# Adaptive-norm products of the first sub-layer on TensorE column tiles, and unread matmuls in TensorE's waits of two attention stages

**Profile.** One profiled execution on the slowest core, in us unless ns is written; L12 is line 12 of the kernel. 1 busy time (PEld: TensorE's weight loads), 2 busy tenths in 40 slices (PEclk: granted clock), 3 DMA queues, 4 the chain that ended last, 5 costly groups with the idle time before them and its releaser, 6 DMA issues.

```text
span 1854.0 us, 21538 instructions
## 1 busy us (share of the span) xinstructions
PE 1634.7 (88%) x7558; PEld 1035.8 (56%) x7559; DVE 751.5 (41%) x860; ACT 618.3 (33%) x870; POOL 344.8 (19%) x196
## 2 busy tenths in 40 slices
PE   2986979997994979988889998988999898899896
PEld 2754758886883664333356664434666443588342
DVE  5168446664107241010065553006555300788102
ACT  1322434442005422111155452115455211676211
POOL 0457048881887000000000000000000000000000
PEclk9985989998996779999999999999999999999999
DMA  9946078784672128999986665998666599999896
GB/s 350 354 146 215 1 260 265 254 263 150 212 242 89 46 91 287 374 375 372 373 277 226 210 230 193 371 374 282 230 225 208 193 369 375 354 346 344 291 376 230
DMA packets 349644, 483.10 MB, mean 261 GB/s; under 512 B 16549, under 2 KB 303735, under 8 KB 349559
## 3 DMA queue, kind: packets, MB, share of 16 engines
q1 hardware_dynamic: 330560, 433.51, 67.9%
q0 software_dynamic: 10368, 37.75, 6.0%
q10 hardware_dynamic: 8631, 10.64, 1.7%
HBM read 480.77 MB, written 4.22 MB: 262 GB/s over the span
## 4 chain that ended last, share of the span: by engine, by line
PE 58%; SPq 18%; DVE 8%; issue 5%; DMA 5%; ACT 4%; ACTq 2%; POOL 0%; DVEq 0%; POOLq 0%
SPq L517 12%; PE ps L1005 6%; SPq L511 6%; PE ps L660 5%; PE ps L996 4%; PE ps L1046 4%; PE ps L998 4%; PE ps L997 4%; PE ps L651 3%; PE ps L1036 3%; PE ps L1037 2%; PE ps L816 2%; PE ps L1038 2%; PE ps L818 2%; PE ps L817 2%
## 5 line engine op out<-in xcount | busy, mean ns | idle before, releaser
L1005 PE MATMUL ps<-ring,ada_bg 128*64 128x512 f32 (+1 forms) x1344 | 273.7, 609 | 26.0 <-DMA ring<-in_moe_w_up 15.1
L1823 DVE TENSOR_TENSOR w_lo<-ring,w_hi 128x2048 fp32r<-128x2048 f32 x108 | 247.1, 2291 | 115.5 <-ACT w_hi L1380 115.4
L1838 DVE TENSOR_TENSOR ada_bg<-ps,g_silu 128x128 f32<-128x128 f32 (+1 forms) x98 | 26.7, 272 | 521.2 <-ACT g_silu L1397 521.2
L1380 ACT ACTIVATE w_hi<-ring 128x2048 fp32r<-128x2048 f32 x108 | 206.2, 1913 | 70.1 <-PE ps L998 70.1
L1046 PE MATMUL ps<-ring,ada_bg 128*64 128x512 f32 (+1 forms) x672 | 161.2, 599 | 21.7 <-DMA ring<-in_moe_w_down 17.2
L1005 PEld LDWEIGHTS ps<-ring,ada_bg 128*64 128x64 f32 (+1 forms) x1344 | 72.4, 129 | 169.2 <-issue 131.1
L1388 ACT ACTIVATE ada_bg<-ps 128x512 f32<-128x512 f32 x98 | 57.9, 591 | 279.9 <-PE ps L1005 279.9
L577 POOL TENSOR_TENSOR ada_bg<-ada_bg,ada_w 128x1024 f32<-128x1024 f32 x50 | 149.2, 2984 | 3.9
L996 PE MATMUL ps<-w_hi,x_hi 128*128 128x512 f32 x336 | 137.0, 408 | 3.7 <-DVE w_lo L1823 3.6
L1022 PEld LDWEIGHTS ps<-k_fold,ada_bg 128*128 128x128 f32 x784 | 96.9, 191 | 63.1 <-issue 52.7
L997 PE MATMUL ps<-w_hi,x_lo 128*128 128x512 f32 x336 | 131.8, 392 | 0.0
(11 more groups left out here) (289 smaller groups left out, 2452.5 us busy)
## 6 DMA issues: line engine op xcount, KB each, us to landing
ring<-in_moe_w_gate SPq DMA_DIRECT2D x192, 512.0 KB, 8.3
ring<-in_moe_w_up SPq DMA_DIRECT2D x192, 512.0 KB, 9.3
ring<-in_moe_w_down SPq DMA_DIRECT2D x192, 512.0 KB, 7.7
ada_w<-in_ada_w POOLq DMA_DIRECT2D x72, 512.0 KB, 4.4
ring_extra<-in_moe_w_gate SPq DMA_DIRECT2D x32, 512.0 KB, 4.9
ring_extra<-in_moe_w_up SPq DMA_DIRECT2D x32, 512.0 KB, 7.1
ring_extra<-in_moe_w_down SPq DMA_DIRECT2D x32, 512.0 KB, 8.2
ring<-in_ada_w SPq DMA_DIRECT2D x24, 512.0 KB, 10.3
```

The costliest lines, as they stand in the source:

```text
L1005: last = mm(ps[row:row + w, c, :], x_raw[:, k, 0:w], m_slot(units[t])[:, q], start=(k < tiles), stop=(k >= KT - tiles))
L1380: do(w_hi[t][:], m_slot(i)[:], ACT.Copy).then_inc(m_w_hi, 1)
L1823: v.tensor_tensor(w_lo[t][:], m_slot(i)[:], w_hi[t][:].bitcast(F32), ALU.subtract).then_inc(m_w_lo, 1)
```

**Old kernel.**

- median of three runs: 1870.39 us (1864.3 to 1872.66)
- the profiled execution's own time / its span: 1855.63 us / 1854.0 us
- busy share of the span: TensorE 88%, VectorE 41%, ScalarE 33%, GpSimd 19%
- first projection begins: 46.84 us
- even stage's heads, first scores to last values: 145.28 to 204.4 us
- odd stage's heads, first scores to output projection: 553.66 to 633.11 us
- granted clock, 20 to 110 us: 1.00
- granted clock, 110 to 120 / 120 to 130 / 130 to 140 us: 0.53 / 0.96 / 0.89
- granted clock, 140 to 180 us / 190 to 230 us: 0.50 / 1.00
- granted clock, 560 to 590 / 590 to 600 / 600 to 620 / 620 to 630 us: 0.50 to 0.58 / 0.76 / 0.50 to 0.54 / 1.00

**Reference program.**

```python
def ada_modulation(c, w, b):           # c (1, 1024), w (1024, 3072)
    m = jax.nn.silu(c) @ w + b
    shift, scale, gate = jnp.split(m, 3, axis=-1)
    return shift, scale, gate

for layer in range(DEPTH):             # DEPTH = 2
    shift, scale, gate = ada_modulation(c, ada_mix_w[layer], ada_mix_b[layer])
    h = modulate(rmsnorm(x, mix_pre_g[layer]), shift, scale)
    y = even_mixer(h, ...) if layer % 2 == 0 else odd_mixer(h, ...)
    x = x + gate[:, None, :] * rmsnorm(y, mix_post_g[layer])
    shift, scale, gate = ada_modulation(c, ada_ffn_w[layer], ada_ffn_b[layer])
    h = modulate(rmsnorm(x, ffn_pre_g[layer]), shift, scale)
    y = swiglu(h, ...) if layer % 2 == 0 else moe(h, ...)
    x = x + gate[:, None, :] * rmsnorm(y, ffn_post_g[layer])
```

**Modification.** The first sub-layer's modulation products move from VectorE to TensorE: the stationary operand is the condition's SiLU repeated over 32 columns, the moving operand a half row of a weight unit, and the four products of a unit go to four 32-row strips of one PSUM bank. VectorE copies the bank to `ada_row`, and a 0/1 selector picks and sums the strips in the matmuls that before multiplied by ones. In addition, `keep_clock` issues matmuls of the identity with a constant of 384 columns into a PSUM bank that nobody reads: 3 ahead of the even stage's first scores, 4 in each of its first three steps, 6 in each of the seven steps of the differential heads, and 4 at the first stick-breaking pair.

```diff
--- before.py
+++ after.py
@@ -83,6 +83,8 @@
     c["strict01"] = (c["strict"] == 0).astype(f32)
     c["iota"] = np.broadcast_to(np.arange(S, dtype=f32), (P, S)).copy()
     c["fold"] = np.concatenate([(k % w == np.arange(w)[None, :]) for w in (P // 2, P // 4)], 1).astype(f32)
+
+    c["ada_sel"] = np.concatenate([np.broadcast_to(k % 64 == 32 * half, (P, P)) for half in range(2)], 1).astype(f32)
 
     half = ROPE // 2
     freqs = (f32(10000.0) ** (-np.arange(half, dtype=f32) / f32(half))).astype(f32)
@@ -159,6 +161,9 @@
 
     lat_sq, lat_v = (y_sb[:, c, :].rearrange("p (i t) -> p i t", i=4) for c in range(2))
     lat_t, lat_r = (xn[:, c, :].rearrange("p (i t) -> p i t", i=4) for c in range(2))
+    ada_row = [ada_fg[:, a:a + 512] for a in (0, 512, 2 * D)]
+    ada_sel = ada_fg[:, 2 * D + 512:2 * D + 768].rearrange("p (h m) -> p h m", h=2)
+    c_rep = ada_fg[:, 2 * D + 768:3 * D].rearrange("p (k m) -> p k m", k=KT)
     rope_t = ada_fg[:, 0:8 * S].rearrange("p (h t) -> p h t", h=8)
     bias = sb("bias", [P, 8, TRI], scope=at)
     bias_w = sb("bias_w", [33, 8], scope=at)
@@ -196,7 +201,8 @@
 
     ps = ctx.enter_context(nc.psum_tensor("ps", [P, 8, 512], F32))
 
-    MOD_BANK, GATE_BANK, XT_BANK = (0, 5, 1, 5), (6, 6, 2, 6), (4, 0, 4, 0)
+    MOD_BANK, GATE_BANK, XT_BANK = (3, 5, 1, 5), (6, 6, 2, 6), (4, 0, 4, 0)
+    ROW_BANK = (3, 0, 0)
     bias_row = nc.dram_tensor("bias_row", (2, 8, TRI), F32, kind="Internal").ap()
     bias_dram = nc.dram_tensor("bias_dram", (2, 8, P, TRI), F32, kind="Internal").ap()
 
@@ -205,7 +211,8 @@
     consts_in, x_in, rows_in = sem("consts_in"), sem("x_in"), sem("rows_in")
     c_ready = sem("c_ready")
     ada_unit_used, even_unit_used, odd_unit_used = sem("ada_unit_used"), sem("even_unit_used"), sem("odd_unit_used")
-    ada_fg_ready, ada_bg_step, ada_bg_ready = sem("ada_fg_ready"), sem("ada_bg_step"), sem("ada_bg_ready")
+    ada_bg_step, ada_bg_ready = sem("ada_bg_step"), sem("ada_bg_ready")
+    c_rep_ready, ada_row_ps, ada_row_sb = sem("c_rep_ready"), sem("ada_row_ps"), sem("ada_row_sb")
     ada_bg_in = [sem(f"ada_bg_in{i}") for i in range(2)]
     mod_ps, mod_used, mod_ready, gate_ps, gate_sb = (sem(n) for n in ("mod_ps", "mod_used", "mod_ready", "gate_ps", "gate_sb"))
     c_in, early_in, ada_multiplied = sem("c_in"), sem("early_in"), sem("ada_multiplied")
@@ -348,7 +355,7 @@
         dve.wait_ge(rs_done, rs_count["dve"])
 
 
-    EARLY_LOADS = [(k_ident[:], A["ident"]), (k_ones[:], A["ones"]), (ada_b_col[:], A["ada_b_cols"]), (pre_col[:], A["pre_cols"])]
+    EARLY_LOADS = [(k_ident[:], A["ident"]), (k_ones[:], A["ones"]), (ada_b_col[:], A["ada_b_cols"]), (pre_col[:], A["pre_cols"]), (ada_sel, A["ada_sel"].rearrange("p (h m) -> p h m", h=2))]
     CONST_LOADS = []
     for name, dst in (("neg_suffix", k_neg_suffix), ("neg_ones", k_neg_ones),
                       ("before", k_before), ("causal", k_causal), ("strict", k_strict), ("strict01", k_strict01),
@@ -595,30 +602,49 @@
             pe.sem_inc(s, CREDIT)
         pe.sem_inc(scat_ps, 2)
 
+        def ada_rows(n, u):
+
+            g, kp = u // 4, u % 4
+            un = Unit(n)
+            un.wait(pe)
+            for i in range(2):
+                for half in range(2):
+                    row = 64 * i + 32 * half
+                    last = mm(ps[row:row + 32, ROW_BANK[g], :], c_rep[:, 2 * kp + i, :],
+                              un.slot[:, i * D + half * 512:i * D + (half + 1) * 512], start=(kp == 0), stop=(kp == 3))
+            last.then_inc(ada_unit_used, 1)
+            if kp == 3:
+                pe.wait_ge(ada_unit_used, u + 1)
+                pe.sem_inc(ada_row_ps, 1)
+
         def shift_scale(m):
 
-            if m > 0:
-                pe.wait_ge(ada_bg_ready, m)
-            acc = ada_fg if m == 0 else ada_bg
+            if m == 0:
+                pe.wait_ge(ada_row_sb, 2)
+                for j in range(16):
+                    row = ada_row[j // KT][:, (j % 4) * P:(j % 4 + 1) * P]
+                    last = mm(ps[:, MOD_BANK[0], j:j + 1], row, ada_sel[:, (j % KT) // 4, 0:1], start=True, stop=True)
+                last.then_inc(mod_ps, 1)
+                pe.sem_inc(mod_used, 1)
+                return
+            pe.wait_ge(ada_bg_ready, m)
             for j in range(16):
-                if m == 0 and j % KT == 0:
-                    pe.wait_ge(ada_fg_ready, j // KT + 1)
-                last = mm(ps[:, MOD_BANK[m], j:j + 1], acc[:, j * P:(j + 1) * P], k_ones[:, 0:1], start=True, stop=True)
+                last = mm(ps[:, MOD_BANK[m], j:j + 1], ada_bg[:, j * P:(j + 1) * P], k_ones[:, 0:1], start=True, stop=True)
             last.then_inc(mod_ps, 1)
+
+        def gate(m):
+
             if m == 0:
-                pe.sem_inc(mod_used, 1)
-
-        def gate(m):
-
-            acc = ada_fg if m == 0 else ada_bg
-            if m == 0:
-                pe.wait_ge(ada_fg_ready, 3)
+                pe.wait_ge(ada_row_sb, 3)
+                for n in range(2):
+                    last = mm(ps[:, GATE_BANK[0] + n, :], ada_sel[:, n, :], ada_row[2], start=True, stop=True)
+                last.then_inc(gate_ps, 1)
+                return
             for n in range(2):
-                last = mm(ps[:, GATE_BANK[m] + n, :], k_ones[:], acc[:, 2 * D + n * 512:2 * D + (n + 1) * 512], start=True, stop=True)
+                last = mm(ps[:, GATE_BANK[m] + n, :], k_ones[:], ada_bg[:, 2 * D + n * 512:2 * D + (n + 1) * 512], start=True, stop=True)
             last.then_inc(gate_ps, 1)
-            if m > 0:
-                pe.wait_ge(gate_ps, m + 1)
-                pe.sem_inc(mod_used, 1)
+            pe.wait_ge(gate_ps, m + 1)
+            pe.sem_inc(mod_used, 1)
 
         def modulation(m):
             shift_scale(m)
@@ -666,7 +692,12 @@
         for v in range(2):
             last = mm(ps[0:8, 1 + v, 0:TRI], bias_w[:], bias_hot[:, v, :], start=True, stop=True)
         last.then_inc(bias_ps, 1)
+        pe.wait_ge(c_rep_ready, 1)
+        for u in range(6):
+            ada_rows(u, u)
         transposes(0)
+        for u in range(6, ADA_UNITS):
+            ada_rows(u, u)
         shift_scale(0)
 
         pe.wait_ge(bias_sb, 1)
@@ -694,6 +725,8 @@
                 mm(ps[:, 2, 0:S], k_ones[:], lat_sq[:, 1, :], start=False, stop=True)
                 mm(ps[:, 2, S:2 * S], k_ones[:], lat_sq[:, 2, :], start=True, stop=True).then_inc(lat_ps, 1)
             features(EVEN_IN0 + 2 + i, 4 + i).then_inc(even_unit_used, 1)
+        for i in range(4):
+            ada_rows(GATE0 + i, ADA_UNITS + i)
 
         wq = Unit(EVEN_UP0)
         wq.wait(pe)
@@ -761,9 +795,15 @@
 
         first_head = [0]
 
+        def keep_clock(n, bank):
+            for _ in range(n):
+                mm(ps[:, bank, 0:TRI], k_ident[:], k_causal[:], start=True, stop=True)
+
+        pe.wait_ge(rot_ps, 1)
+        pe.wait_ge(rope_ready, 1)
+        keep_clock(3, 7)
         pe.wait_ge(proj_dve, 6)
         pe.wait_ge(proj_act, 6)
-        pe.wait_ge(rope_ready, 1)
 
         def even_maps(i):
             if i < DIL_H:
@@ -775,6 +815,8 @@
         for i in range(H0 + 3):
             if i < H0:
                 softmax_head(i, even_maps(i), 1)
+            if i <= 2:
+                keep_clock(4, 7)
             if 2 <= i < H0 + 2:
                 transpose_head(i - 2, 2)
             if i >= 3:
@@ -890,6 +932,9 @@
             i = H0 + j
             if j < DIFF_H:
                 softmax_head(i, [(qT[64 * m:64 * m + HD, j, :], kT[64 * m:64 * m + HD, j, :]) for m in range(2)], 2)
+            if j >= 3:
+                pe.wait_ge(o_sb, i - 4)
+            keep_clock(6, 6 + (i - 3) % 2)
             if 2 <= j < DIFF_H + 2:
                 transpose_head(i - 2, 4)
             if j >= 3:
@@ -1146,6 +1192,7 @@
                 do(ada_bg[:, g * D:(g + 1) * D] if k == 0 else w, w, ACT.Copy, scale=c_silu[:, k:k + 1]).then_inc(ada_multiplied, 1)
 
         act.wait_ge(c_in, 16)
+        do(c_rep, c_col[:].unsqueeze(2).to_broadcast([P, KT, 32]), ACT.Silu).then_inc(c_rep_ready, 1)
         do(c_silu[:], c_col[:], ACT.Silu).then_inc(c_ready, 1)
         for dst, src in CONST_LOADS:
             act.dma_start(dst, src).then_inc(consts_in, 16)
@@ -1493,31 +1540,13 @@
             last.then_inc(hT_dve, 1)
 
 
-        dve.wait_ge(c_ready, 1)
-        def ada(n, u):
-
-            g, kp = u // 4, u % 4
-            un = Unit(n)
-            un.wait(dve)
-            acc = ada_fg[:, g * D:(g + 1) * D]
-            for i in range(2):
-                k = 2 * kp + i
-                w = un.slot[:, i * D:(i + 1) * D]
-                if k == 0:
-                    ins = v.tensor_scalar(acc, w, c_silu[:, k:k + 1], None, ALU.mult)
-                else:
-                    ins = v.scalar_tensor_tensor(out=acc, in0=w, scalar=c_silu[:, k:k + 1], in1=acc, op0=ALU.mult, op1=ALU.add)
-                if i == 0:
-                    chain.link(ins)
-            ins.then_inc(ada_unit_used, 1)
-            dve.wait_ge(ada_unit_used, u + 1)
```

(19 more changed lines are left out.)

**Effect.** The edit cost 0.61% of the run time.

The change made the kernel slower: 1874.99 us (median of 20 runs, 1863.03 to 1886.03) against 1862.40 us of the kernel before, timed beside it (20 runs, 1851.29 to 1874.89). The ratio is 1.0061, 95% interval [1.004, 1.0082]. The profiled execution took 1867.62 us, its span is 1865.9 us.

A forecast was written before the change was run, and what follows sets the result against it. Where the change acts, three limits were said to alternate. The first stage gave zero plus 1 to 2 us, the odd stage net 5 to 6 us, in all about 7 us: 1863 us, range 1849 to 1875.

The forecast's parts named there:

- what the unread matmuls cost in the odd stage: Differential heads: extra matmuls ahead of the second head and of the last head's values cost 4 us.
- what the clock returns: Odd stage: a kept clock returns 8 us in stick-breaking and 1.5 us in the output projection.
- The first stage: Up to the even output projection: 2.5 - 4.5 + 4.4 - 2, so zero, plus 1 to 2 us for clock.
- an earlier start of the heads: Even stage: 10.48 us of VectorE products disappear before the first attention, but only about 4.4 us is saved.
- the gate's products: Before the query projection: 16 products of 512 columns on TensorE cost about 4.5 us if four column tiles overlap.
- a little for the clock: First stage: 1 to 2 us gained from a higher clock when GpSimd stops.
- What the prediction expected of VectorE beside GpSimd: Even stage: until GpSimd ends at about 181 us, a head's normalisation takes 4.27 us instead of 0.55.
- The first term: Kernel start: with products on TensorE, two of eight units remain behind the transposes; first projection 2.5 us earlier.
- A clock that the unread matmuls don't hold: At the unread matmuls: they last longer than the waits they fill, making the kernel slower.

**Why the prediction was wrong.**

The forecast was 1863 us, 7 us faster than 1870; measured were 1874.99 against 1862.40 us, 0.61% slower. The direction was wrong; that 1874.99 us still lies just inside the stated range of 1849 to 1875 is no merit of the argument.

**Main cause.** The unread matmuls, products of constants that only keep TensorE busy, come six to a step of the differential heads. In steps 0 and 1 they stand ahead of the next head's scores, in step 6 ahead of the last head's values, and the chain waits for both. With these 18 matmuls cut to one column, and everything else of the change kept, instruction for instruction, the kernel took 1.0002 times the time of the kernel before [0.9975, 1.0029], where the whole change takes 1.0061 [1.004, 1.0082]. With all 42 of these heads cut it was 1.0009 [0.9985, 1.0033], so the 24 that stand in waits cost nothing that can be measured.

**The step that failed: what the unread matmuls cost in the odd stage.** The prediction put 4 us on them, for the time that they take in front of the second head and of the last values. The differential heads took 35.10 us before and 43.27 with the change, 8.2 us more. In front of the second head's scores they made its work on VectorE start 2.1 us later, with VectorE idle for 2.07 us. Behind the last transposes, 5.65 us instead of 3.14 went by to the first stick-breaking scores, 2.5 us more: the six took 4.04 us, and the head's own products gave part of it back: at a granted clock of 1.00 instead of 0.55, its values of 256 columns took 0.60 and 0.59 us instead of 1.06 and 1.00. So far the 4 us were about right. The other 3.6 us are a term that the prediction put at nothing: VectorE's chain from the second head to the last normalisation took 31.6 us instead of 28.1. The later start met GpSimd's operations in another phase: one normalisation took 4.31 us instead of 2.66, the last one 4.47 instead of 2.83, while the operations that add biases and take maxima took the same, 1.0 and 1.1 us. With the 18 matmuls present this chain took 31.6 to 34.1 us in three kernels, without them 26.2 to 29.9 in eight; that it is the phase that lengthens it is read from these rows, no run varied it alone. With the matmuls only in the waits, the heads took 36.2 to 36.7 us in three kernels.

**The term beside it: what the clock returns.** 8 us were forecast for stick-breaking and 1.5 for the output projection. Both were the author's estimates, which no run shows. They rest on rows of the kernel before: TensorE waited about 6 us per head for VectorE, with the clock at 0.50 to 0.58 from 560 to 590 us; from 596 to 619 us TensorE was the limit, and a product took 1.22 us, against 0.70 once the clock had risen to 1.00; and the output projection took 29.4 us against 27.8 of the even one. What the runs showed is less. Stick-breaking took 42.30 us instead of 44.35. One profile is a weak witness here: over five kernels with full matmuls in steps 2 to 5 it took 41.8, 42.3, 44.0, 46.0 and 46.7 us, mean 44.2, and over six without them 44.4, 46.2, 48.0, 48.0, 49.9 and 51.1, mean 47.9. The clock gives 3 to 4 us there. The granted clock tells why it isn't 8: in the changed kernel it was 1.00 from 590 until 610 us, then 0.66, after TensorE had waited 2.36 us for VectorE inside the pairs. Warming the heads didn't warm the stage behind them. The output projection took 29.39 us, as before (29.40), since its first stretch again ran at 0.83. In the time of the whole kernel even the 3 to 4 us don't show: with full matmuls in the waits it was 1.0002, with all cut to one column 1.0009. So in the odd stage's profile the heads' 8 us stand against 2, and both terms of the forecast missed, the cost and the return.

**The first stage: zero gain, as forecast, by partly other terms.** The prediction expected 2.5 us from an earlier first projection and 4.4 from an earlier start of the heads, against 4.5 for the gate's products and 2 for unread matmuls, and a little for the clock. Without any unread matmul the moved products gave a ratio of 0.9997 [0.9972, 1.0021]. What the prediction expected of VectorE beside GpSimd held: the heads' first scores came 5.9 us earlier in the change, but four of their normalisations took 4.27 us each before GpSimd stopped (start of its last operation 178.72 us before, 179.80 after), against 0.55 us for the same two operations once it was done. The traces show these times, not what makes VectorE slower beside GpSimd. The output projection came 1.3 us earlier in the change's profile, which is scatter: it began at 203.2 to 206.7 us in six kernels with the moved products, mean 204.9, and at 201.8 to 209.1 in five without them, mean 205.2, while the first scores came at 138.8 against 145.2 us in the mean. Nothing of the earlier start is left, where the prediction kept 4.4 us of it. The first term was too large: in the six kernels with the moved products the first projection began between 45.30 and 49.05 us, mean 47.6, against 46.84 before. The granted clock had fallen to 0.66 to 0.68 between 30 and 50 us in the change (1.00 before), and without unread matmuls, at 0.56 to 0.61 there, the reduction took 5.58 us instead of 3.58. The gate's 16 products took 3.64 us, near the 4.5 forecast, which assumed an overlap of the four column tiles that no row of the kernel before shows. That the terms came out at zero together is in part luck.

**A clock that the unread matmuls don't hold**, so that they last longer than the waits they fill, would have been another way to a slower kernel. It didn't occur: the clock was 1.00 from 560 to 580 us and 0.83 in the ten after. The kernel became slower with the clock held.

**What stays open.** The odd stage of the two profiles accounts for 6.1 of the 11.9 us between their spans, the stretch ahead of the even output projection for -1.3. Another 1.7 us are a gather at the lower clock (10.2 us at 0.70 instead of 8.5 at 0.84), 2.9 and 2.5 us lie in the dense and expert parts. The dense part's share is scatter: its 350.4 us against 347.5 lie within the 347.1 to 351.9 us of five kernels that have the code of the kernel before up to there. Stage times of single profiles don't add up to the timed differences, either: with all 42 matmuls cut to one column the odd stage took 85.0 us, hardly less than the change's 85.6, although the whole was about 0.5% faster. What rests on more is the time of the whole kernel. Cutting the 18 matmuls returned about 0.6%, 11 us, with intervals of 0.2 to 0.3% on either ratio; the two profiled spans differ by 8.7 us, 6.6 of it in the differential heads. Left out altogether in place of cut, they gave 1.0032 [1.0007, 1.0057]. That kernel has 18 matmuls fewer ahead of the experts, and a wait of 2.94 us in one expert that no other kernel has; whether this is the rest of its loss, the runs don't show.

**What to carry to other kernels.**

Filler work belongs only where the engine is already waiting and nothing that others wait for stands behind it: in a pipelined loop the first steps, before the other engine has fallen behind, and the last steps, where the pipeline drains, are not such places (18 matmuls there cost 0.6% here, 24 in the waits nothing that can be measured). A late start can cost more than its own length, when operations of the chain behind it take longer at one time than at another: here the same normalisation took 2.66 or 4.31 us beside GpSimd's work, and 3.6 us came on top of the 2.1 us of the later start. Before counting what a kept clock returns, look whether the stage behind has waits of its own after which it is lower again (0.66 after 2.36 us here). And when a few instructions are added ahead of large branching code, compare the time of that code too, with the same number of nearly free instructions as the control.

**What the runs showed of the hardware.**

Instructions that take hardly any time (0.54 to 0.80 us for six) can cost 0.99%, by all signs by where they push the code behind them. With 24 matmuls of one column added in the odd stage, the kernel before took 1.0099 times as long [1.0064, 1.0135], its expert part 1168.8 us instead of 1154.0, with added waits of 4.58 and 5.13 us after the first record of two experts; with 24 full ones it was 1.0087 and 1170.7 us. With 18 full ones the added waits, 1.93 and 3.14 us, stood after the thirteenth record: six matmuls fewer ahead, and, as a float32 matmul appears as two records, the wait twelve records later. With all 42 full ones the expert part took 1154.15 us: more instructions, no such added wait. The list of DMA queues has one packet of the instruction queue (16 KB) in each of these waits but one: those of 4.46 and 5.34 us with 24 full ones, of 4.58 and 5.13 with 24 of one column, of 3.14 with 18, and not that of 1.93. The kernel before has one too while TensorE works on the first of these experts (935.91 to 939.55 us), with no wait. That TensorE waits there for instructions, as the expectations call it, fits these packets, but is a reading: the rows say "issue". Which positions make TensorE wait, these runs don't tell.

Four products on the four column strips overlapped almost fully in float32: 16 products of 512 columns took 3.64 us, 0.23 us each, while two full-width products of 512 columns in the same kernel took 1.98 us, 0.99 each. So on four strips a product took about a quarter of the full-width time (0.23 against 0.99 us), both at a granted clock of 1.00.
